# Modulation tiles on the sync engine's queue, two more weight tiles, and an earlier score fold

**Trace summary.** One profiled execution on the slowest core, in us unless ns is written; L12 is line 12 of the kernel. 1 busy time (PEld: TensorE's weight loads), 2 busy tenths in 40 slices (PEclk: granted clock), 3 DMA queues, 4 the chain that ended last, 5 costly groups with the idle time before them and its releaser, 6 DMA issues.

```text
span 597.1 us, 8563 instructions; the slowest of 8 cores (593.3 to 597.1 us)
## 1 busy us (share of the span) xinstructions
PE 563.6 (94%) x3163; PEld 448.5 (75%) x3163; DVE 307.0 (51%) x482; ACT 172.3 (29%) x234; POOL 78.3 (13%) x105
## 2 busy tenths in 40 slices
PE   2599999999999999999999999999999999689996
PEld 2488888888888888888888888978968986466641
DVE  3399857677677677543311312488348763321111
ACT  4423442232232322322212113355341552221000
POOL 2000101211211111000000000529830000000000
PEclk8589999999999999999999999999999999979999
DMA  8997285977977977832554553049384679999994
GB/s 186 352 338 254 65 284 181 281 253 246 303 238 260 312 228 265 256 119 93 212 211 157 204 188 121 20 120 328 137 244 181 212 234 334 340 337 333 343 333 179
DMA packets 24521, 138.54 MB, mean 232 GB/s; under 512 B 2848, under 2 KB 3104, under 8 KB 12192
## 3 DMA queue, kind: packets, MB, share of 16 engines
q1 hardware_dynamic: 16416, 108.62, 55.0%
q0 software_dynamic: 8064, 29.36, 15.0%
HBM read 137.71 MB, written 0.26 MB: 231 GB/s over the span
## 4 chain that ended last, share of the span: by engine, by line
PE 82%; DMA 8%; DVE 4%; SPq 2%; issue 2%; ACT 2%; DVEq 0%; ACTq 0%
PE ps L1074 19%; PE ps L1075 19%; PE ps L1076 19%; PE ps L1252 9%; DMA ring<-stream 6%; PE ps L1130 2%; PE ps L1131 2%; DMA h<-xT 2%; PE ps L1135 2%; PE ps L1214 2%; PE ps L1216 2%; PE ps L1215 2%; SPq L353 2%; PE ps L1091 1%; PE ps L1349 1%
## 5 line engine op out<-in xcount | busy, mean ns | idle before, releaser
L767 DVE TENSOR_TENSOR w_lo<-raw,w_hi 128x2048 fp32r<-128x2048 f32 x29 | 66.5, 2292 | 115.6 <-ACT w_hi L521 115.6
L1074 PE MATMUL ps<-n_hi,w_hi 128*128 128x512 f32 x312 | 121.4, 389 | 0.0
L1075 PE MATMUL ps<-n_lo,w_hi 128*128 128x512 f32 x312 | 121.4, 389 | 0.0
L1076 PE MATMUL ps<-n_hi,w_lo 128*128 128x512 f32 x296 | 115.1, 389 | 0.0
L521 ACT ACTIVATE w_hi<-raw 128x2048 fp32r<-128x2048 f32 x29 | 55.4, 1911 | 80.8 <-PE ps L1076 80.5
L1074 PE MATMUL ps<-mid,w_hi 128*128 128x512 f32 (+1 forms) x208 | 74.3, 357 | 0.0
L1075 PE MATMUL ps<-mid,w_hi 128*128 128x512 f32 (+1 forms) x208 | 74.1, 356 | 0.0
L1076 PE MATMUL ps<-mid,w_lo 128*128 128x512 f32 (+1 forms) x208 | 74.1, 356 | 0.0
L1074 PEld LDWEIGHTS ps<-n_hi,w_hi 128*128 128x128 f32 x312 | 58.6, 188 | 12.3
L1075 PEld LDWEIGHTS ps<-n_lo,w_hi 128*128 128x128 f32 x312 | 58.6, 188 | 12.0
L727 DVE SCALAR_TENSOR_TENSOR ada_ring<-ada_ring,sc 128x1024 f32<-128x1024 f32 x56 | 66.2, 1221 | 1.5 <-DMA ada_ring<-ada_rest 1.5
(11 more groups left out here) (249 smaller groups left out, 740.9 us busy)
## 6 DMA issues: line engine op xcount, KB each, us to landing
ring<-stream SPq DMA_DIRECT2D x59, 1024.0 KB, 15.5
ada_ring<-ada_rest POOLq DMA_DIRECT2D x56, 512.0 KB, 7.5
raw<-up SPq DMA_DIRECT2D x18, 1024.0 KB, 7.7
raw<-down SPq DMA_DIRECT2D x11, 1024.0 KB, 4.8
slab<-ada_head SPq DMA_DIRECT2D x8, 1024.0 KB, 22.5
first_raw<-first_up SPq DMA_DIRECT2D x8, 512.0 KB, 19.6
h<-xT SPq DMA_DIRECT2D x4, 512.0 KB, 12.0
ring<-xw SPq DMA_DIRECT2D x1, 800.0 KB, 4.6
```

The source lines that it names most:

```text
L767: v.tensor_tensor(w_lo[u % 2][:], raw[u % 2][:], w_hi[u % 2][:].bitcast(F32), ALU.subtract).then_inc(lo_done, 1)
L1074: pe.matmul(dst, whi, xhi, start=first, stop=False, skip_group_check=True)
L1075: pe.matmul(dst, whi, xlo, start=False, stop=False, skip_group_check=True)
L1076: return pe.matmul(dst, wlo, xhi, start=False, stop=last, skip_group_check=True)
```

**Old kernel.**

| | us |
|---|---|
| median of 3 runs (lowest to highest) | 598.71 (598.51 to 599.59) |
| the profiled execution's own time | 598.62 |
| span of its slowest core, core 2 (all cores 593.3 to 597.1) | 597.1 |
| PE busy | 563.6 (94%) |
| DVE busy | 307.0 (51%) |
| ACT busy | 172.3 (29%) |
| POOL busy | 78.3 (13%) |
| DVE idle for modulation tiles (DMA ada_ring<-ada_rest), in total | 1.5 |
| DMA, hardware queue q1 | 108.62 MB, 55.0% of 16 engines |
| DMA, software queue q0 | 29.36 MB, 15.0% of 16 engines |

**Task.**

```python
# l = 0; D_MODEL 1024, D_FF 2816, N_MOD 9, SEQ 512
mod = silu(c) @ w_ada + b_ada                     # 9 vectors of 1024
sh1, sc1, gt1, sh2, sc2, gt2, sh3, sc3, gt3 = split(mod, 9)
n1 = rmsnorm(h, g_ffn1) * (1 + sc1) + sh1
h = h + 0.5 * gt1 * ((silu(n1 @ w1) * (n1 @ w3)) @ w2)          # FFN 1
n = rmsnorm(h, g_mix) * (1 + sc2) + sh2
q_sb, k_sb, v_sb, q_d, k_d, v_d, q_i, k_i, w_i = split(n @ w_in)
y_sb = stick_breaking_attention(q_sb, k_sb, v_sb)               # 8 heads
# sparse attention: score[t,s] = sum_h w_i[t,h] relu(q_i[t,h] . k_i[s]), 128 best causal keys
y_d = dsa_attention(rmsnorm(q_d), rmsnorm(k_d), v_d, q_i, k_i, w_i)
g_sb, g_d = split(sigmoid(n @ w_gate + b_gate))
h = h + gt2 * ((g_sb * (y_sb @ w_proj_sb) + g_d * (y_d @ w_proj_dsa)) @ w_out)
n3 = rmsnorm(h, g_ffn2) * (1 + sc3) + sh3
h = h + 0.5 * gt3 * ((silu(n3 @ w1b) * (n3 @ w3b)) @ w2b)       # FFN 2
```

**Modification.** The 56 modulation tiles are issued by SyncE, interleaved with the weight units in the order in which VectorE uses them; GpSimd issues no DMA any more. The reserve for software descriptors is cut from 16 KB to 512 B per partition, and the space holds two more ring tiles, so that the first 12 units of the stream have tiles of their own, instead of 10. The first two of them are loaded ahead of the down weights of FFN 1, and every later unit goes into the tile that became free two units earlier. The score fold goes ahead of the second group of the first gate instead of behind it. Four semaphores of the x loads are used again for ring tiles.

```diff
--- before.py
+++ after.py
@@ -58,8 +58,13 @@
 V_D = V_U + 2 * UP_PAIRS
 V_END = V_D + UP_PAIRS
 RING = 9
-FIRST_SLOTS = RING + 1
-ADDED_SLOTS = {V_K + 1: [10, 11, 14], V_V1: [12, 13, 19, 16], V_GD + 1: [15, 18], V_GD + 3: [17]}
+SPARE = 2
+FIRST_SLOTS = SPARE + RING + 1
+S_ACT = SPARE
+S_WLO0, S_WLO1, S_WHI0, S_WHI1, S_NLO, S_KSB, S_VSB, S_KEYS, S_PT, S_LOGIT, S_NHI = range(SPARE + RING, SPARE + RING + 11)
+ADDED_SLOTS = {V_K + 1: [S_WLO1, S_WHI0, S_KSB], V_V1: [S_WHI1, S_NLO, S_NHI, S_KEYS], V_GD + 1: [S_VSB, S_LOGIT],
+               V_GD + 3: [S_PT]}
+SCRATCH = 512
 FREED_WITH = {k: v for v, slots in ADDED_SLOTS.items() for k in slots}
 SLOTS = FIRST_SLOTS + len(FREED_WITH)
 ORDER = list(range(FIRST_SLOTS))
@@ -101,7 +106,7 @@
 def layer_kernel(nc, columns, xT, ada_head, ada_rest, first_up, up1, down1, xw, gate_bias, stream, out):
     ctx = ExitStack()
     with ctx:
-        place = [16640]
+        place = [SCRATCH + 256]
 
         def sb(name, shape, dt=F32, at=None):
             n = 1
@@ -171,7 +176,9 @@
         token_rstd = sb("token_rstd", [P, NB], at=ada_at + 1024)
 
 
-        ring_at = [mid_at + i * 4 * SLOT for i in range(RING)]
+        spare_at = place[0]
+        place[0] += SPARE * 4 * SLOT
+        ring_at = [spare_at + i * 4 * SLOT for i in range(SPARE)] + [mid_at + i * 4 * SLOT for i in range(RING)]
         ring_at += [raw_at + i * 4 * SLOT for i in (4, 5, 2, 3)] + [n_lo_at + 4 * SLOT]
         ring_at += [raw_at, raw_at + 4 * SLOT, mid_at + RING * 4 * SLOT, mid_at + (RING + 1) * 4 * SLOT, n_hi_at, n_hi_at + 4 * SLOT]
         ring = [sb(f"ring{i}", [P, SLOT], at=at) for i, at in enumerate(ring_at)]
@@ -253,7 +260,7 @@
         own_n_done, own_h_done = sem("own_n_done"), sem("own_h_done")
         own_step = sem("own_step")
 
-        ring_in = [sem(f"ring_in{i}") for i in range(SLOTS)]
+        ring_in = [sem(f"ring_in{i}") for i in range(SLOTS - len(x_in))] + x_in
         hu_hi, hu_lo, w_used = sem("hu_hi"), sem("hu_lo"), sem("w_used")
         staged, q_turned, bias_in = sem("staged"), sem("q_turned"), [sem(f"bias_in{y}") for y in range(2)]
 
@@ -289,7 +296,7 @@
 
         def arrived(hu):
             k = SLOT_OF[hu // 2]
-            return ring_in[k], 16 * ((k < 2 * KD) + SLOT_OF[:hu // 2 + 1].count(k))
+            return ring_in[k], 16 * ((k < 2 * KD or k >= SLOTS - len(x_in)) + SLOT_OF[:hu // 2 + 1].count(k))
 
         def used(u):
 
@@ -329,23 +336,24 @@
         def _(sp_q):
             def load(v):
                 slot = SLOT_OF[v]
-                if v < RING:
-                    sp_q.wait_ge(down_units, v + 1)
-                elif v == RING:
+                if v < SPARE + RING:
+                    if v >= SPARE:
+                        sp_q.wait_ge(down_units, v - SPARE + 1)
+                elif v == SPARE + RING:
                     sp_q.wait_ge(down_tiles, 2 * KD)
                 elif BEFORE[v] is not None:
                     sp_q.wait_ge(w_used, 2 * BEFORE[v] + 2)
                 else:
                     sp_q.wait_ge(w_used, 2 * FREED_WITH[slot] + 2)
-                    if slot == 14:
+                    if slot == S_KSB:
                         sp_q.wait_ge(z_done, 2)
-                    elif slot == 15:
+                    elif slot == S_VSB:
                         sp_q.wait_ge(ysb_mm, 1)
-                    elif slot == 16:
+                    elif slot == S_KEYS:
                         sp_q.wait_ge(lg_mm, NT)
-                    elif slot == 17:
+                    elif slot == S_PT:
                         sp_q.wait_ge(yd_mm, 1)
-                    elif slot == 18:
+                    elif slot == S_LOGIT:
                         sp_q.wait_ge(p_t, NT)
                 if v == V_X:
                     sp_q.dma_start(ring[slot][:, 0:KD * XW], xw).then_inc(ring_in[slot], 16)
@@ -371,17 +379,46 @@
                 sp_q.dma_start(first_raw[k % FIRST_RING][:], first_up[k]).then_inc(ring_in[KD + k], 16)
             load_up(4)
             load_up(5)
-            for u in range(6, UNITS1):
+
+            def load_ada(t):
+                if t == 0:
+                    sp_q.wait_ge(rounded, 2)
+                    sp_q.wait_ge(rstd_wide, 1)
+                elif t == 2:
+                    sp_q.wait_ge(lo_done, KD)
+                elif t >= 4:
+                    sp_q.wait_ge(ada_sum, t - 3)
+                sp_q.dma_start(ada_ring[t % 4][:], ada_rest[t]).then_inc(ada_in[t % 4], 16)
+
+            def load_unit(u):
                 sp_q.wait_ge(lo_done, splits_upto(u - 2))
                 if u < 2 * UP_PAIRS:
                     load_up(u)
                 else:
                     sp_q.dma_start(raw[u % 2][:].rearrange("p (k n) -> p k n", n=D),
                                    down1[u - 2 * UP_PAIRS]).then_inc(raw_in[u % 2], 16)
-                v = u - 2 * UP_PAIRS - 3
-                if 0 <= v < RING:
-                    load(v)
-            for v in range(UNITS1 - 2 * UP_PAIRS - 3, V_END):
+
+            for t in range(4):
+                load_ada(t)
+            load_unit(6)
+            load_unit(7)
+            for i in range(2, UP_PAIRS - 1):
+                freed = [t + 4 for t in ADA_ROUNDS[i] if t + 4 < ADA_TILES]
+                for t in freed[:2]:
+                    load_ada(t)
+                load_unit(2 * i + 4)
+                for t in freed[2:5]:
+                    load_ada(t)
+                load_unit(2 * i + 5)
+                for t in freed[5:]:
+                    load_ada(t)
+            for v in range(SPARE):
+                load(v)
+            for u in range(2 * UP_PAIRS + 2, UNITS1):
+                load_unit(u)
+                if u >= 2 * UP_PAIRS + 3:
+                    load(SPARE + u - 2 * UP_PAIRS - 3)
+            for v in range(SPARE + UNITS1 - 2 * UP_PAIRS - 3, V_END):
                 load(v)
             for c in range(2):
                 sp_q.wait_ge(h3, c + 1)
@@ -424,15 +461,6 @@
             g.tensor_scalar(key_bias[:], key_bias[:], cols[:, C_FIRST:C_FIRST + 1], -BIG, ALU.is_lt,
                             ALU.mult).then_inc(consts, 1)
 
-
-            pool.wait_ge(rounded, 2)
-            pool.wait_ge(rstd_wide, 1)
-            for t in range(ADA_TILES):
-                if t >= 4:
-                    pool.wait_ge(ada_sum, t - 3)
-                elif t >= 2:
-                    pool.wait_ge(lo_done, KD)
-                pool.dma_start(ada_ring[t % 4][:], ada_rest[t]).then_inc(ada_in[t % 4], 16)
 
             def lo(hu):
                 pool.wait_ge(hu_hi, SPLITS.index(hu) + 1)
@@ -1316,9 +1344,9 @@
             pe.wait_ge(qsb_done, 2)
             pe.wait_ge(qn_done, 1)
             turn(qn, 3, 0, qd_t)
-            group(V_G1, 4, 0, 256, n_own)
             pe.wait_ge(score_add, NT)
             pe.matmul(ps[:, 7, :], folds[:], score[:], start=True, stop=True, skip_group_check=True).then_inc(score_fold, 1)
+            group(V_G1, 4, 0, 256, n_own)
 
             def keys(n):
 
@@ -1470,7 +1498,7 @@
 
 
 def build_program():
-    nc = bass.Bass("TRN2", target_bir_lowering=False)
+    nc = bass.Bass("TRN2", target_bir_lowering=False, dynamic_dma_scratch_size=SCRATCH)
 
     def dram(name, shape, kind="ExternalInput"):
         return nc.dram_tensor(name, shape, F32, kind=kind).ap()
```

**Effect.** The kernel needs nearly the same time, 0.36% less.

The changed kernel takes 0.9964 of the time of the kernel before (95% interval 0.9947 to 0.998). Three runs took 596.11, 596.68 and 596.69 us, against a median of 598.58 us for six runs of the kernel before (598.12 to 599.59). In three further runs (614.85 to 632.29 us) cores of one die had a lower granted clock, and such slow runs are left out of every ratio. The gain is about 2.1 us (1.2 to 3.2 us by the interval).

The account below looks back on a forecast made before the run. The prediction saw the end as a race between TensorE and one stream of 1 MB weight units: 598.7 - 3.0 = 595.7 us, taken as 595.5 us because some cores lose over 4 us; range 593.6 to 597.5 us.

Parts of the forecast that it names:

- A lead of two units, 6.2 us: Weight stream: two more ring tiles let loads issue two units earlier, at 3.1 us each, so it lands 6.2 us earlier.
- Only about 3 us of it are path: End of kernel: TensorE waits only ahead of the last three units, becomes the bound after about 3 us; the rest is slack.
- The size, 3.0 us: Whole kernel: the gain taken off 598.7 us, giving 595.7 us before the adjustment for some cores.
- the end that TensorE would reach without waits: Last ten units: at 1.72 us each from 573.16 us they would end at 590.3 us instead of 593.1 us.
- the step from 595.7 down to 595.5 us: End of kernel: some cores lose over 4 us there, so the forecast was lowered from 595.7 to 595.5 us.
- The queue move costs and brings nothing: Modulation tiles on the hardware queue: should cost nothing; DVE waited only 1.5 us for them, and the chain there is matmuls.
- The rival: Shared queue: modulation tiles wait behind 1 MB units, nine rounds lose 4.5 us in all, giving 600.2 us; chance of slower 0.04.
- The fold is off the path: Score fold ahead of a gate group: its 1.06 us moves, nothing is removed, and the chain around it stays TensorE.

**Why the prediction was right, and where 1 us of it went.**

The prediction was 595.5 us; the ratio of 0.9964 puts the changed kernel at 596.5 us.

**The main cause.** The kernel gains because two more ring tiles of 1 MB let the weight stream end earlier than TensorE needs it. Before, TensorE on the slowest core waited for each of the last three units of FFN 2, and the transfers ended at about 588.8 us; after, they end at about 582.5 us, and no core waits. With the modulation tiles moved to the sync engine's queue and the score fold moved, but no tile added, the kernel took 598.99 us against 598.81 us before (ratio 1.0001); with one tile added, the fold moved and the modulation tiles left on the software queue it took 595.77 us (ratio 0.9952).

**A lead of two units, 6.2 us.** The prediction had the stream end two units earlier, carried by the time in which the DMA engines idle for want of free tiles. Right in its size: the transfers end about 6.3 us earlier, 6.0 us as the mean of the cores. The idle time that was filled is another than the prediction named. The two units are issued at 256.45 us, beside the down weights of FFN 1, and the rate from 254 to 283 us rose from 119 and 93 GB/s (in two stretches of 14.9 us) to 214 and 139 GB/s. From 381 to 391 us the share of busy DMA engines is 0.01 in both kernels, and from 461 to 471 us it is 0.35 before and 0.29 after.

**Only about 3 us of it are path.** Right, and this is the step that matters. The stream's busy share of nearly 1.0 over the last 100 us suggested that every microsecond of lead would come off the end. The timeline of TensorE's matmuls (PE) said otherwise: back to back until three units before the end. With one tile instead of two, and so half the lead, the kernel took 596.05 us, as little as with two. With 2.7 us of matmuls left out of FFN 2, on a second chip, the changed kernel took 593.81 us, while the kernel before stayed at 596.41 us against 596.49 us whole (the changed kernel was not measured whole on that chip).

**The size, 3.0 us.** Too large. The changed kernel's own runs give 2.1 us; with one tile the ratios were 0.9956 and 0.9952, which are 2.6 and 2.9 us, and the intervals of all three overlap. Two terms were mis-sized. The first is the end that TensorE would reach without waits. The prediction took ten units at 1.72 us from 573.16 us, which end at 590.3 us, and set that against the real end of 593.1 us. But 593.1 us is the end of the last record with its tail, and 590.3 us leaves the tail off: a unit on its own takes 1.94 us and each further one in an unbroken row adds 1.72 us. The difference of 2.8 us was then rounded up to 3.0 us. In the changed kernel ten unbroken units took 17.39 us; from 573.16 us they would end at 590.55 us, 2.5 us earlier than the kernel before did. These lines show it, the last unit before (core 2) and the last ten after (core 0):

```profile
591.13 1.94 PE L1252 MATMUL ps<-ring,mid_own 128*64 128x512 f32 x8 [0.54 <-DMA ring<-stream]
```

```profile
573.58 17.39 PE L1280 MATMUL ps<-ring,mid_own 128*64 128x512 f32 x80
```

The other 0.4 us is the later start of the slowest core, 573.58 instead of 573.16 us. Its cause is not shown; among the cores of the changed kernel these starts lie up to 4.0 us apart.

The second term is the step from 595.7 down to 595.5 us, for cores that lose over 4 us at the end. One core did lose 4.0 us (core 7, whose last ten units ran from 571.21 to 592.58 us), but it had started its last ten units 2.0 us before the slowest core and was not the one that remained. Once no core waits for data, the slowest core is the one whose matmuls reach their full pace last, near the start of FFN 1. At first the matmuls of 512 columns start 0.43 us apart (512 columns at 1.2 GHz, the lower of the two levels of TensorE's clock), then 0.23 us apart. Core 0 and core 1 of the changed kernel show it, each with its first such matmul and the two around the change of pace:

```profile
29.63 0.77 PE L1158 MATMUL ps<-n_hi,w_hi 128*128 128x512 f32 x1 [2.95 <-ACT n_hi L537]
34.89 0.62 PE L1158 MATMUL ps<-n_hi,w_hi 128*128 128x512 f32 x1
35.32 0.43 PE L1159 MATMUL ps<-n_hi,w_lo 128*128 128x512 f32 x1
```

```profile
27.46 0.76 PE L1158 MATMUL ps<-n_hi,w_hi 128*128 128x512 f32 x1 [2.95 <-ACT n_hi L537]
30.58 0.56 PE L1159 MATMUL ps<-n_hi,w_lo 128*128 128x512 f32 x1
30.98 0.39 PE L1158 MATMUL ps<-n_hi,w_hi 128*128 128x512 f32 x1
```

```profile
core: us from the first to the last instruction, mean granted TensorE clock
core 0: 595.0 us, clock 0.991
core 1: 591.0 us, clock 0.977
```

Core 0 began 2.2 us after core 1, came to the full pace 4.3 us after it, and its span is 4.0 us longer. On all eight cores the last ten units start 538.0 to 538.9 us after the change of pace, and in all five kernels with one or two tiles added, the slowest core is the one that came to the full pace last. The mean granted clock does not follow it: it is 0.991 on core 0, the slower of the two. The first matmul alone does not tell the slowest core: with one tile added, the core that began last (29.81 us) came to the full pace at 33.35 us and ended at 593.4 us, while the slowest one (594.4 us) began at 28.79 us and came to it at 34.90 us. What sets the moment is not shown. Waits for the stream at the end had hidden such differences: in the kernel before, core 7 came to the full pace 1.3 us before core 4 (33.02 and 34.34 us), and both have a span of 596.6 us.

**The queue move costs and brings nothing.** Right. VectorE's wait of 1.5 us for modulation tiles went to none, their median time from issue to landing rose only from 7.5 to 7.9 us, and TensorE waits for none of it in either kernel. The rival, that VectorE would split weights late and lose 4.5 us, did not come: VectorE stands idle ahead of its splits for 115.6 us in all in both kernels. The same 16 engines move the same bytes: the Trainium skill, DMA: Bandwidth & Descriptors, section Issuing engines are not separate DMA queues, says that transfers issued by different engines end up on the same 16 DMA engines. The ratio of 1.0001 agrees with it.

**The fold is off the path.** Right. With the fold behind the gate group again the kernel took 595.95 us, as little as with the fold moved, though the search of the best keys then started 3.8 us later; no wait of TensorE between 440 and 500 us changed.

**What to carry to other kernels.**

When a stream has the DMA engines full at the end, look for idle DMA time earlier and at what keeps the loads from using it; here it was free tiles. Then find out how far behind the consumer is: the gain is the smaller of the stream's lead and of what the consumer loses by its waits, here 2.5 us, and further tiles bring slack alone. Count that loss from the same point to the same point, tails of the records included. Memory can be found in a reserve, but measure the move that frees it and the memory apart: here only the memory earned anything, and half of the reserve was enough for one tile without the move. Where the stream and its consumer end close together, as on the second chip, expect less.

**What the runs showed of the hardware.**

The kernel before, whose stream sets its end, took 598.58 and 598.81 us (medians on two occasions), and 596.49 us on a second chip. The windows view from 490 to 570 us shows the stream's rate, first for the kernel before, core 2, then on the second chip for the kernel before with 12 matmuls of FFN 2 left out, core 7:

```profile
490.00:570.00 80.00, 72.66 (x670) 47.93 (x668) 20.95 (x52) 15.61 (x34) 0.00 (x0) 0.94 1.00 336
```

```profile
490.00:570.00 80.00, 72.67 (x660) 47.10 (x656) 21.47 (x54) 15.83 (x34) 0.00 (x0) 0.94 0.99 340
```

All eight cores of the first ran at 333 to 337 GB/s there, and all eight of the second at 340 to 343 GB/s. Some 2% of a stream of 100 us are 2 us (an estimate), about the difference of the two times; that this is its whole cause was not tried apart. The Trainium skill, HBM Reference, section Specifications (TRN2), gives about 358 GB/s per core when both cores of a pair stream. From 490 to 570 us the traces stay 4 to 7% below it; later a core can be above it, as core 2 of the kernel before, which moved 418 GB/s from 586 to 588 us, when cores 3 and 5 moved 20 and 25 GB/s.
